# Squares and probability blocks summed elementwise, and tile 0's tap and scratch stores moved, in a streaming encoder layer

## The chip, the cores and the metric

One launch on the 8 cores of one Trainium2 chip. Each core runs the same program on one prompt stream of 8192 frames and two running sample streams of 16 frames. The metric is the device time of the slowest core in microseconds. The engines are TensorE (PE, with its weight loads as PEld), VectorE (DVE), ScalarE (ACT), GpSimd (POOL) and SyncE (SP, which here issues DMAs). DMAs that cast float32 to bfloat16 are issued from POOL's queue, all others from SP's.

## The reference, cut to what matters

One layer of width 1024 with a convolution and a gated recurrence in one branch, windowed attention with 8 heads of 128 in the other, and a convolutional feed-forward block:

```python
def rms_norm(x, g):
    r = lax.rsqrt(jnp.mean(xf * xf, axis=-1, keepdims=True) + EPS)
    return (xf * r * g).astype(x.dtype)

h = rms_norm(x, p['norm_mix_g'])
u, q, k, v, gl = jnp.split(h @ p['w_in'], SPLITS, axis=-1)
u, new_rnn_conv = causal_dwconv(u, rnn_conv_prev, ...)      # width 4
y_rnn, new_h = rglru(u, rnn_h_prev, ...)                    # gates, scan
q, k = rms_norm(q, ...), rms_norm(k, ...)                   # per head
p = jnp.exp(s - mx); denom = jnp.sum(p, axis=-1) + jnp.exp(sink - mx)
y_attn = einsum(p / denom, v)                               # window of 3 chunks of 64 frames
mixed = g_rnn * (y_rnn @ w_rnn_proj) + g_attn * (y_attn @ w_attn_proj)
x = x + mixed @ w_out
h2 = rms_norm(x, p['norm_ffn_g'])
a, b = jnp.split(h2 @ w_up, 2, axis=-1)
a, new_ffn_conv = causal_dwconv(a, ffn_conv_prev, ...)      # width 3
x = x + (gelu(a) * b) @ w_down
```

## The kernel before, in words

Activations lie transposed, channels on the partitions. A core's prompt is cut into 16 tiles of 512 frames (stream "p"); the two sample streams, 32 frames in all (stream "s"), ride along with tile 0. A tile has a front and a back. `front(t)`: `n1` (the first norm), then units U (conv and recurrence of 128 channels), Q and K (a head's projection and norm), V, and A (attention of 128 frames and four heads). `back(t)`: `mid` (gates and the two branch projections), `outp` (output projection, residual and the second norm's squares), `up` (22 pairs of feed-forward blocks with the width-3 conv) and `down`. The front of tile t is issued beside the back of tile t-1.

Nothing is ordered by hand: every operation is recorded with an engine, the buffers that it reads and writes, an estimated duration and a due time `P.v` (in tiles). A planner (`Prog.schedule`) then simulates the engines, always takes the operation with the smallest due time that could start, hands out buffers from pools, and so fixes the order on each engine and queue. On the chip each engine goes through its list in that order and waits on semaphores. Pools have a number of buffers and a cap for a class: PSUM has 8 banks with at most 4 for B (backs), 3 for F (fronts) and 3 for G (short ones: norm sums, gate products, scores, denominators); the `lt` pool has 5 buffers, at most 3 for F and 3 for B.

Weights: a ring of 11 buffers, each holding one block of 1024 x 128. In tile 0 `weight` loads a block from the float32 input with a casting DMA on POOL's queue and stores the bfloat16 block to a scratch tensor (`wsc`) with a DMA on SP's queue; this store waits on SP for its load. In the tiles after that the block comes from the scratch, by SP. There are 118 blocks of 1024 rows (numbers 50 and up belong to `outp`, `up` and `down`) and 8 short ones ("third", for `down`).

A norm (`norm_begin`, `norm_part`, `norm_end`) squares the 8 channel blocks on ACT (L699) and sums over partitions and blocks with 8 matmuls against a matrix of ones (L701) into one PSUM bank, taken at the first of these and freed after L708; then come Ln and Exp on ACT and 8 scalings on DVE (L713). An attention unit has two probability blocks of 128 keys x 512 (four heads, 128 queries), one only in the first unit of each head group of tile 0. The denominator is a ones-matmul over each (L927), the values another matmul over each (L932). `conv` multiplies the product in PSUM by the newest tap on ACT (L723), adds the history of the tile before to the first 2 or 3 columns (L726, on POOL, on DVE for tile 0), and adds the other taps on DVE (L730).

Of the kernel before, what the change touches and what calls it, by code (L numbers as in the profile page):

```python
# [9 lines left out]
AF = mybir.ActivationFunctionType  # L10
# [413 lines left out]
def t_pe(n):
    return max(n / 2400.0, 0.058) + 0.003


def build_program(T):
# [37 lines left out]
    P = Prog(nc)  # L466
# [44 lines left out]
    pt_s = P.sbuf("pt_s", [128, 2, 64], BF16)  # L511
    banks = [P.psum(f"ps{i}", [128, 512], F32) for i in range(8)]

    PS = Pool("ps", [b[:, :] for b in banks], caps={"B": 4, "F": 3, "G": 3})
    RING = Pool("ring", [ring[:, i, :] for i in range(NRING)], 
                dsems={q: [P.dsem(f"{q}ring{i}") for i in range(NRING)] for q in ("sp", "pool")})
    FS = Pool("fs", [(fset[:, i], ucb_t[:, i, :]) for i in range(2)])
    SQ = Pool("sq", [sq_t[:, i, :] for i in range(3)])
    LT = Pool("lt", [lt_t[:, i, :] for i in range(5)], caps={"F": 3, "B": 3})
    TT = Pool("tt", [tt_t[:, i, :] for i in range(7)])  # L520
    MB = Pool("mb", [mb_t[:, i, :] for i in range(4)])
    PT = Pool("pt", [pT[:, i, :] for i in range(4)])
# [12 lines left out]
    def sbf(pool, s):  # L535
        return Buf(SMALL[pool.name] if s.id == "s" else pool)
# [80 lines left out]
    def weight(ti, blk, third=False):  # L617
        buf = Buf(RING)
        n = 768 if third else 1024
        src = w3_d if third else wb_d  # L620
        sc = wsc3 if third else wsc
        key = ("w3" if third else "w", blk)
        v0 = P.v
        P.v = v0 - 0.04
        if ti == 0:
            P.dma(lambda e: e.dma_start(out=buf.t[:, 0:n], in_=src[blk, :, :]), None, reads=XG, writes=[buf], queue="pool", nbytes=128 * n * 4,
                  ringload=True)
            ds = d_wst[wst_n[0] % 8]
            wst_n[0] += 1
            P.v = v0  # L630
            P.dma(lambda e: e.dma_start(out=sc[blk, :, :], in_=buf.t[:, 0:n]), ds, reads=[buf], writes=[key], nbytes=128 * n * 2)
        else:
            P.dma(lambda e: e.dma_start(out=buf.t[:, 0:n], in_=sc[blk, :, :]), None, reads=[key], writes=[buf], nbytes=128 * n * 2,
                  ringload=True)
        P.v = v0
        return buf
# [52 lines left out]
        s.k = lambda g: kTs[:, g, :]  # L689
        return s  # L690

    def norm_begin(s):
        s.nps = Buf(PS, "G")

    def norm_part(s, m):
        W = s.W
        sqb = sbf(SQ, s)
        nps = s.nps
        P.add("act", lambda e: e.activation(out=sqb.t[:, 0:W], in_=s.x(m), func=AF.Square), reads=[s.xk(m)], writes=[sqb],  # L699
              dur=t_act(W))  # L700
        P.add("pe", lambda e: e.matmul(nps.t[:, 0:W], lhsT=onesb[:, :], rhs=sqb.t[:, 0:W], start=(m == 0), stop=(m == 7)),  # L701
              reads=[sqb, "onesb"], writes=[nps], dur=t_pe(W))

    def norm_end(s, pg, dst, dkeys):
# [15 lines left out]
    def conv(ps, acc, acckey, s, ntap, wcol, bcol, hc, hckey, hal, halkeys):  # L720
        W, L = s.W, s.L
        nh = ntap - 1
        P.add("act", lambda e: e.activation(out=acc()[:, 0:W], in_=ps.t[:, 0:W], func=AF.Identity, bias=bcol, scale=wcol(ntap - 1)),  # L723
              reads=[ps] + DVK, writes=[acckey], dur=t_act(W, 2))
        if s.id == "s" or s.t > 0:
            P.add("dve" if s.t == 0 else "pool", lambda e: e.tensor_tensor(  # L726
                out=segv(acc()[:, 0:W], s)[:, :, 0:nh], in0=segv(acc()[:, 0:W], s)[:, :, 0:nh], in1=hc, op=ALU.add),
                reads=[acckey, hckey], writes=[acckey], dur=0.2)
        for k in range(1, ntap):
            P.add("dve", lambda e, k=k: e.scalar_tensor_tensor(  # L730
                out=segv(acc()[:, 0:W], s)[:, :, k:L], in0=segv(ps.t[:, 0:W], s)[:, :, 0:L - k], scalar=wcol(ntap - 1 - k),
                in1=segv(acc()[:, 0:W], s)[:, :, k:L], op0=ALU.mult, op1=ALU.add),
                reads=[ps, acckey] + DVK, writes=[acckey], dur=t_dve(W) + 0.05)
        P.add("dve", lambda e: e.tensor_copy(out=hal, in_=segv(ps.t[:, 0:W], s)[:, :, L - nh:L]), reads=[ps], writes=halkeys,
              dur=0.17)
# [44 lines left out]


    def n1(s):
        norm_begin(s)
        for m in range(8):
            norm_part(s, m)
        norm_end(s, P_GM, s.ha, s.hak)
# [108 lines left out]
    def att_unit(s, g, j, first):  # L895
        if s.id == "p":
            c0, nq = j * 128, 128
            kbs = []
            if not (first and j == 0):
                kbs.append((0, kT[:, g, j * 128:(j + 1) * 128], [("kprev",) if j == 0 else ("kp", g)], vb[:, j, g, :], ("vb", j), 128))  # L900
            kbs.append((1, kT[:, g, (j + 1) * 128:(j + 2) * 128], [("kp", g)], vb[:, j + 1, g, :], ("vb", j + 1), 128))
        else:
            c0, nq = j * 16, 16
            kbs = [(0, kTc[:, j, g, :], ["kTc"], vc[:, j, g, :], "vc", 128),
                   (1, kTs[:, g, c0:c0 + 16], [("ks", g)], vbs[0:16, j, g, :], ("vbs", j), 16)]
        N = 4 * nq
        qk = [("ya" + s.id, g, j)]
        pts = []
        for (kb, kv_, kk, vv, vk, nk) in kbs:
            sp_ = Buf(PS, "G")  # L910
            pt = sbf(PT, s)
            sb = sbf(LT, s)
            P.add("pe", lambda e, sp_=sp_, kv_=kv_, nk=nk: e.matmul(sp_.t[0:nk, 0:N], lhsT=kv_, rhs=s.yat[:, 4 * g:4 * g + 4, c0:c0 + nq],  # L913
                                                                    start=True, stop=True),
                  reads=kk + qk, writes=[sp_, sb, pt], dur=t_pe(N))
            P.add("dve", lambda e, sp_=sp_, sb=sb, nk=nk, kb=kb: e.tensor_tensor(  # L916
                out=sb.t[0:nk, 0:N].rearrange("p (h q) -> p h q", h=4), in0=sp_.t[0:nk, 0:N].rearrange("p (h q) -> p h q", h=4),
                in1=btab[0:nk, kb, 4 * g:4 * g + 4, 0:nq], op=ALU.add), reads=[sp_, "btab"], writes=[sb], dur=t_dve(N))
# [334 lines left out]
```

How the kernel before makes its waits and increments, by code:

```python
        def emit(name, e, tail=False):  # L354
            for op in streams.get(name, []):
                for sem, val in op.waits:
                    e.wait_ge(sem, val)
                ins = None
                for fn in op.fns:
                    ins = fn(e)
                if op.is_dma:
                    ins.then_inc(op.dsem.sem, 16)
                elif op.needs_sig:
                    ins.then_inc(eng_sems[name], 1)
            if tail:
                for sem, val in finals:
                    e.wait_ge(sem, val)
```

## Time and profile before

| | |
|---|---|
| three runs, us | 3974.52, 3982.32, 4207.09; median 3982.32 |
| the profiled execution's own time | 3986.18 us |
| its span, slowest core (core 4) | 3984.6 us |
| spans of the 8 cores | 3971.7 to 3984.6 us |
| mean granted TensorE clock of the cores | 0.986 to 0.989 |
| busy: PE / DVE / ACT / POOL | 97% / 63% / 71% / 5% |

The profile is one execution, seen on its slowest core. Busy shares are over the span; the windows below give them by stage. PE's matmuls overlap in the pipeline, so the mean duration of one (some 380 ns for 512 columns) is not the interval at which they follow one another. L numbers are lines of the kernel before.

### The profile page before, as it was taken

How to read it: one execution, taken by the hardware profiler on the slowest of the kernel's cores; microseconds unless marked ns; L12 is line 12 of the kernel's file. 1: busy time of each engine (PE TensorE's matmuls, PEld its weight loads, DVE VectorE, ACT ScalarE, POOL GpSimd, SP SyncE). 2: the span in 40 equal slices, each digit the busy share in tenths (PEclk: the TensorE clock that was granted, in tenths of full speed). 3: DMA queues.
4: the chain of work that ended last, by engine and by line, in shares of the span. 5: the costliest groups of instructions: out<-in, count | busy, mean ns of one | idle time of the engine just before them, and what ended most of it. 6: DMA issues, size and time to landing. Idle time of an engine off the chain costs nothing.

```text
span 3984.6 us, 65039 instructions; the slowest of 8 cores (3971.7 to 3984.6 us)
## 1 busy us (share of the span) xinstructions
PE 3846.6 (97%) x18520; PEld 1780.6 (45%) x18892; DVE 2496.1 (63%) x4576; ACT 2827.6 (71%) x4650; POOL 212.2 (5%) x752
## 2 busy tenths in 40 slices
PE   5788999999999999999999999999999999999989
PEld 2344444444444444444444444444444444444434
DVE  5656476574756757576575756757475675757634
ACT  6767577686867768586786867768586776858642
POOL 2111100000000000000000000000000000000000
PEclk8899999999999999999999999999999999999999
DMA  8599845546454554545546455554646555565544
GB/s 181 98 192 196 224 138 154 162 139 184 136 180 140 146 172 137 182 138 171 147 137 186 134 180 139 155 161 139 184 136 181 139 141 179 135 181 140 154 133 141
DMA packets 325196, 626.70 MB, mean 157 GB/s; under 512 B 36784, under 2 KB 55376, under 8 KB 320720
## 3 DMA queue, kind: packets, MB, share of 16 engines
q1 hardware_dynamic: 305984, 588.68, 50.3%
q0 software_dynamic: 18864, 33.82, 6.0%
q8 instruction: 164, 2.69, 0.3%
q14 instruction: 184, 1.51, 0.1%
HBM read 589.54 MB, written 67.09 MB: 165 GB/s over the span
## 4 chain that ended last, share of the span: by engine, by line
PE 91%; DMA 3%; issue 2%; DVE 2%; ACT 1%; SPq 0%; DVEq 0%; ACTq 0%; POOLq 0%; POOL 0%
PE ps L643 83%; PE ps L883 1%; PE ps L701 1%; PE ps L927 1%; PE ps L932 1%; PE ps L913 1%; PE ps L804 1%; DMA ring<-wb 1%; PE ps L849 1%; DMA ring<-wsc 1%; DMA xt<-xp 0%; DVE tt L730 0%; DMA wsc<-ring 0%; DMA yp<-xt 0%; DVE hTb L713 0%
## 5 line engine op out<-in xcount | busy, mean ns | idle before, releaser
L643 PE MATMUL ps<-hTb,ring 128*128 128x512 bf16 x5550 | 1270.1, 380 | 17.5 <-DVE hTb L713 8.2
L643 PE MATMUL ps<-hTa,ring 128*128 128x512 bf16 x4240 | 1006.8, 383 | 35.0 <-DMA ring<-wsc 20.1
L643 PEld LDWEIGHTS ps<-hTb,ring 128*128 128x128 bf16 x5632 | 549.5, 98 | 673.2 <-issue 20.4
L643 PEld LDWEIGHTS ps<-hTa,ring 128*128 128x128 bf16 x4352 | 426.5, 99 | 546.8 <-issue 52.6
L643 PE MATMUL ps<-actb,ring 128*128 128x512 bf16 x2750 | 625.3, 379 | 3.7 <-issue 0.2
L730 DVE SCALAR_TENSOR_TENSOR tt<-ps,prm_s,tt 128x511 f32<-128x511 f32 x704 | 522.9, 745 | 47.8 <-POOL tt L726 23.8
L643 PEld LDWEIGHTS ps<-actb,ring 128*128 128x128 bf16 x2816 | 275.6, 98 | 332.4 <-issue 1.6
L965 ACT ACTIVATE tt<-ps,dv 128x512 f32<-128x512 f32 x256 | 174.0, 680 | 290.2 <-PE ps L643 289.4
L723 ACT ACTIVATE tt<-ps,prm_s 128x512 f32<-128x512 f32 x352 | 271.0, 771 | 121.2 <-PE ps L643 107.8
L1034 DVE TENSOR_TENSOR actb<-ps,tt 128x512 bf16<-128x512 f32 x352 | 239.9, 685 | 169.6 <-PE ps L643 165.7
L806 ACT ACTIVATE fset<-ps,dv 128x512 f32<-128x512 f32 x248 | 157.2, 684 | 195.1 <-PE ps L804 194.6
L730 DVE SCALAR_TENSOR_TENSOR fset<-ps,prm_s,fset 128x511 f32<-128x511 f32 x372 | 276.8, 744 | 29.0 <-POOL fset L726 16.9
L977 DVE TENSOR_TENSOR mq<-ps,tt 128x512 bf16<-128x512 f32 x128 | 87.1, 690 | 280.2 <-ACT tt L969 206.9
L1050 DVE TENSOR_TENSOR xt<-ps,xt 128x512 f32<-128x512 f32 x128 | 88.3, 690 | 247.2 <-PE ps L643 247.2
L643 PE MATMUL ps<-yr,ring 128*128 128x512 bf16 x1006 | 233.9, 380 | 1.0
L643 PE MATMUL ps<-mq,ring 128*128 128x512 bf16 x993 | 229.1, 380 | 3.2 <-DVE mq L987 1.6
L643 PE MATMUL ps<-ya,ring 128*128 128x512 bf16 x992 | 230.4, 379 | 1.8
L1030 ACT ACTIVATE tt<-tt 128x512 f32<-128x512 f32 x352 | 210.1, 623 | 21.2 <-DVE tt L730 18.2
L699 ACT ACTIVATE sq<-xt 128x512 bf16<-128x512 f32 x256 | 154.5, 623 | 69.3 <-DVE xt L999 23.4
L984 DVE TENSOR_TENSOR mb<-ps,tt 128x512 bf16<-128x512 f32 x128 | 88.3, 690 | 149.2 <-ACT tt L969 57.8
L1030 ACT ACT_TABLE_LOAD x139 | 178.3, 1283 | 3.1 <-DVE tt L730 0.6
L916 DVE TENSOR_TENSOR lt<-ps,btab 128x512 f32<-128x512 f32 x254 | 168.1, 683 | 16.8 <-PE ps L913 16.3
(184 smaller groups left out, 4471.5 us busy)
## 6 DMA issues: line engine op xcount, KB each, us to landing
ring<-wsc SPq DMA_DIRECT2D x1770, 256.0 KB, 2.7
xt<-xp SPq DMA_DIRECT2D x64, 512.0 KB, 6.1
yp<-xt SPq DMA_DIRECT2D x32, 1024.0 KB, 5.3
ring<-wb POOLq DMA_DIRECT2D x118, 256.0 KB, 7.3
wsc<-ring SPq DMA_DIRECT2D x118, 256.0 KB, 6.9
ring<-wsc SPq DMA_DIRECT2D x120, 192.0 KB, 2.5
ring<-w POOLq DMA_DIRECT2D x8, 192.0 KB, 7.2
wsc<-ring SPq DMA_DIRECT2D x8, 192.0 KB, 6.7
```

The lines of the kernel that those rows point to most:

```text
L643: fns.append(lambda e, kc=kc: e.matmul(pbuf.t[:, 0:W], lhsT=wbuf.t[:, kc * 128:(kc + 1) * 128], rhs=rhs(k0 + kc), start=start and kc == 0, ...
L699: P.add("act", lambda e: e.activation(out=sqb.t[:, 0:W], in_=s.x(m), func=AF.Square), reads=[s.xk(m)], writes=[sqb], dur=t_act(W))
L723: P.add("act", lambda e: e.activation(out=acc()[:, 0:W], in_=ps.t[:, 0:W], func=AF.Identity, bias=bcol, scale=wcol(ntap - 1)), reads=[ps] ...
L730: P.add("dve", lambda e, k=k: e.scalar_tensor_tensor(out=segv(acc()[:, 0:W], s)[:, :, k:L], in0=segv(ps.t[:, 0:W], s)[:, :, 0:L - k], scal ...
L806: P.add("act", lambda e, pg=pg, col=col, dvc=dvc: e.activation(out=fs.t[0][:, col, 0:W], in_=pg.t[:, 0:W], func=AF.Exp, scale=-1.0, bias=d ...
L916: P.add("dve", lambda e, sp_=sp_, sb=sb, nk=nk, kb=kb: e.tensor_tensor(out=sb.t[0:nk, 0:N].rearrange("p (h q) -> p h q", h=4), in0=sp_.t[0 ...
L965: P.add("act", lambda e, g=g, ps=ps, half=half, m=m, W=W: e.activation(out=g.t[:, 0:W], in_=ps.t[:, 0:W], func=AF.Exp, bias=dv[:, DV_NBG + ...
L977: P.add("dve", lambda e, g=g, ps=ps, s=s, m=m, W=W: e.tensor_tensor(out=s.mq(m), in0=ps.t[:, 0:W], in1=g.t[:, 0:W], op=ALU.mult), reads=[g ...
L984: P.add("dve", lambda e, g=g, ps=ps, mb=mb, W=W: e.tensor_tensor(out=mb.t[:, 0:W], in0=ps.t[:, 0:W], in1=g.t[:, 0:W], op=ALU.mult), reads= ...
L1030: P.add("act", lambda e, g=g, W=W: e.activation(out=g.t[:, 0:W], in_=g.t[:, 0:W], func=AF.Gelu), reads=[g], writes=[g], dur=t_act(W), tset ...
L1034: P.add("dve", lambda e, g=g, ps=ps, s=s, i=i, W=W: e.tensor_tensor(out=s.ac(i), in0=ps.t[:, 0:W], in1=g.t[:, 0:W], op=ALU.mult), reads=[g ...
L1050: P.add("dve", lambda e, s=s, ps=ps, m=m: e.tensor_tensor(out=s.x(m), in0=ps.t[:, 0:s.W], in1=s.x(m), op=ALU.add), reads=[ps, s.xk(m)], wr ...
```

## The change

Four edits, and the planner orders everything anew.

1. Norms: `norm_begin` gets a number `nsum` and an accumulator from the `lt` pool. Square 0 is written to it in float32 by ACT; squares 1 to nsum-2 are added to it on POOL; square nsum-1 is added with a bfloat16 result, and this goes through the ones-matmul. Squares from nsum on have a matmul each as before. `n1` uses 8 for tiles 1 to 15 and 1 (as before) for tile 0; `outp` uses 6 in every tile.
2. Attention of the prompt: where there are two probability blocks, DVE adds them (bfloat16, into a buffer of the `mb` pool) and one ones-matmul sums the result.
3. Width-4 conv of tile 0 (both streams): the newest tap by a DVE `tensor_scalar` in place of ACT.
4. Of the blocks from 50 on and the 8 short ones, every fourth and fifth (by number modulo 5) isn't stored to the scratch in tile 0, but in tile 1 or 2. Until then it is loaded from the float32 input by POOL's queue. That is 14 blocks for tile 1 and 14 for tile 2, of 126.

The caps of F and G on PSUM go from 3 to 4, that of F on `lt` from 3 to 4. The planner's estimate for a matmul changes by under 1 ns at 512 columns; for an add on POOL it reckons 0.15 + 0.0018 us an element.

```diff
+def t_pool(n):
+    return 0.15 + n * 0.0018
...
-    return max(n / 2400.0, 0.058) + 0.003
+    return max(n / 2370.0, 0.061)
...
-    PS = Pool("ps", [b[:, :] for b in banks], caps={"B": 4, "F": 3, "G": 3})
+    PS = Pool("ps", [b[:, :] for b in banks], caps={"B": 4, "F": 4, "G": 4})
...
-    LT = Pool("lt", [lt_t[:, i, :] for i in range(5)], caps={"F": 3, "B": 3})
+    LT = Pool("lt", [lt_t[:, i, :] for i in range(5)], caps={"F": 4, "B": 3})
...
-        if ti == 0:
+        when = 0 if (blk < 50 and not third) else (0, 0, 0, 1, 2)[blk % 5]
+        if ti <= when:
             P.dma(lambda e: e.dma_start(out=buf.t[:, 0:n], in_=src[blk, :, :]), None, ..., queue="pool", ...)
-            ds = d_wst[wst_n[0] % 8]
...
+            if ti == when:
+                ds = d_wst[wst_n[0] % 8]
...
+                P.dma(lambda e: e.dma_start(out=sc[blk, :, :], in_=buf.t[:, 0:n]), ds, reads=[buf], writes=[key], ...)
...
-    def norm_begin(s):
+    def norm_begin(s, nsum):
         s.nps = Buf(PS, "G")
+        s.nsum = nsum
+        s.nacc = sbf(LT, s)
...
+        nps, acc = s.nps, s.nacc
+        last = s.nsum - 1
+        if m == 0 and last > 0:
+            P.add("act", lambda e: e.activation(out=acc.t[:, 0:W], in_=s.x(0), func=AF.Square), ...)
+            return
...
+        if m < last:
+            P.add("pool", lambda e: e.tensor_tensor(out=acc.t[:, 0:W], in0=acc.t[:, 0:W], in1=sqb.t[:, 0:W], op=ALU.add), ...)
+            return
+        if m == last and last > 0:
+            P.add("pool", lambda e: e.tensor_tensor(out=sqb.t[:, 0:W], in0=acc.t[:, 0:W], in1=sqb.t[:, 0:W], op=ALU.add), ...)
+        P.add("pe", lambda e: e.matmul(nps.t[:, 0:W], lhsT=onesb[:, :], rhs=sqb.t[:, 0:W], start=(m == last), stop=(m == 7)), ...)
...
+        if s.t == 0 and ntap == 4:
+            P.add("dve", lambda e: e.tensor_scalar(out=acc()[:, 0:W], in0=ps.t[:, 0:W], scalar1=wcol(ntap - 1), scalar2=bcol,
+                                                   op0=ALU.mult, op1=ALU.add), reads=[ps] + DVK, writes=[acckey], dur=t_dve(W))
+        else:
+            P.add("act", lambda e: e.activation(out=acc()[:, 0:W], in_=ps.t[:, 0:W], func=AF.Identity, ...)
...
-        norm_begin(s)
+        norm_begin(s, 8 if s.t > 0 else 1)
...
+        if s.id == "p" and len(pts) == 2:
+            pd = Buf(MB)
+            P.add("dve", lambda e: e.tensor_tensor(out=pd.t[:, 0:N], in0=pts[0][0].t[:, 0:N], in1=pts[1][0].t[:, 0:N], op=ALU.add), ...)
+            dsrc = [(pd, 128)]
+        else:
+            dsrc = [(pt, nk) for (pt, vv, vk, nk) in pts]
...
-            norm_begin(s)
+            norm_begin(s, 6)
```

## Rows read from the trace of the kernel before

**Rows 1.** The page's head and its first part: busy us, share, instructions.
```profile
span 3984.6 us, 65039 instructions; the slowest of 8 cores (3971.7 to 3984.6 us)
...
PE 3846.6 (97%) x18520; PEld 1780.6 (45%) x18892; DVE 2496.1 (63%) x4576; ACT 2827.6 (71%) x4650; POOL 212.2 (5%) x752
```
**Rows 2.** Busy us by engine in four windows: length, engines, PE clock, DMA share, GB/s.
```profile
22.00:160.00 138.00, 84.13 (x456) 37.25 (x466) 88.45 (x251) 106.35 (x277) 16.87 (x39) 0.78 0.62 131
160.00:255.00 95.00, 84.19 (x614) 41.80 (x625) 39.81 (x98) 56.56 (x138) 17.25 (x34) 0.94 0.90 183
255.00:460.00 205.00, 181.96 (x1287) 89.11 (x1310) 134.94 (x335) 143.21 (x250) 38.60 (x80) 0.95 0.92 203
460.00:3830.00 3370.00, 3353.39 (x15541) 1549.24 (x15853) 2152.03 (x3748) 2472.30 (x3904) 122.70 (x553) 1.00 0.54 156
```
**Rows 3.** Waits of PE from 460 us on: total us, times, longest.
```profile
PE ps L643 <- DVE hTb L713: 7.2, 1, 7.2
PE ps L643 <- DVE mq L987: 1.6, 1, 1.6
```
**Rows 4.** Waits of PE (166 to 456 us) and of SP's queue (160 to 460).
```profile
PE ps L643 <- DMA ring<-wsc: 20.1, 5, 10.3
...
SPq L357 <- DMA ring<-wb: 189.3, 77, 16.5
...
SPq L357 <- DMA kso<-ck: 8.2, 1, 8.2
```
**Rows 5.** Groups by line and shape: busy us, mean ns of one; idle before.
```profile
L999 DVE TENSOR_TENSOR xt<-ps,xt 128x512 f32<-128x512 f32 x128 | 88.3, 690 | 98.4 <-PE ps L643 97.4 <-PE ps L701 1.0
...
L699 ACT ACTIVATE sq<-xt 128x512 bf16<-128x512 f32 x256 | 154.5, 623 | 69.3 <-DVE xt L999 23.4 <-PE ps L701 20.5 <-DMA xt<-xp 17.4
...
L723 ACT ACTIVATE fset<-ps,prm_s 128x512 f32<-128x512 f32 x124 | 96.0, 774 | 63.7 <-PE ps L643 61.6
...
L987 DVE TENSOR_TENSOR mq<-mq,mb 128x512 bf16<-128x512 bf16 x128 | 54.4, 425 | 12.2 <-DVE mb L984 1.4
...
L701 PEld LDWEIGHTS ps<-sq,onesb 128*128 128x128 bf16 x256 | 25.2, 98 | 45.1 <-issue 23.6
...
L927 PEld LDWEIGHTS ps<-pT,onesb 128*128 128x128 bf16 x254 | 24.6, 98 | 36.1 <-issue 7.7
...
L723 ACT ACTIVATE actb<-ps,prm_s 128x32 f32<-128x32 f32 x8 | 2.9, 364 | 0.0
...
L999 DVE TENSOR_TENSOR xss<-ps,xss 128x32 f32<-128x32 f32 x8 | 1.5, 184 | 7.0 <-PE ps L643 7.0
```
**Rows 6.** The same view, POOL's instructions.
```profile
L1118 POOL COPY vb<-vb 128x256 bf16<-128x256 bf16 x15 | 9.4, 627 | 83.9 <-PE ps L932 73.0 <-ACT vb L886 10.9
...
L757 POOL TENSOR_TENSOR hcu<-hcu,hct 128x16 f32<-128x16 f32 x17 | 4.3, 254 | 2.2
...
L761 POOL TENSOR_TENSOR hcu<-hcu,hct 128x8 f32<-128x8 f32 x17 | 4.1, 239 | 2.2
...
L578 POOL IOTA actb<- 128x2048 f32 x1 | 1.9, 1917 | 0.4 <-POOLq L431 0.4
```
**Rows 7.** Timeline around one tile's first norm.
```profile
718.92 1.14 ACT L699 ACTIVATE sq<-xt 128x512 bf16<-128x512 f32 x2
...
719.76 0.59 PE L701 MATMUL ps<-sq,onesb 128*128 128x512 bf16 x2
```
**Rows 8.** Timeline of PE in tile 0's front: start, us, what.
```profile
65.29 0.58 PE L701 MATMUL ps<-sq,onesb 128*128 128x512 bf16 x1 [1.25 <-ACT sq L699]
...
116.63 0.38 PE L701 MATMUL ps<-sq,onesb 128*128 128x512 bf16 x1
```
**Rows 9.** Waits of all engines, 22 to 166 us.
```profile
ACT sq L847 <- PE ps L643: 15.3, 6, 7.7
```
**Rows 10.** DMA queues, 255 to 460 us: packets, MB, share of the 16 engines.
```profile
q0 software_dynamic: 9407, 16.58, 56.3%
q1 hardware_dynamic: 13009, 24.83, 35.3%
```

More of the change, by code:

```diff
@@ L624, in weight @@
         P.v = v0 - 0.04
-        if ti == 0:
+        when = 0 if (blk < 50 and not third) else (0, 0, 0, 1, 2)[blk % 5]
+        if ti <= when:
             P.dma(lambda e: e.dma_start(out=buf.t[:, 0:n], in_=src[blk, :, :]), None, reads=XG, writes=[buf], queue="pool", nbytes=128 * n * 4,
                   ringload=True)
-            ds = d_wst[wst_n[0] % 8]
-            wst_n[0] += 1
-            P.v = v0
-            P.dma(lambda e: e.dma_start(out=sc[blk, :, :], in_=buf.t[:, 0:n]), ds, reads=[buf], writes=[key], nbytes=128 * n * 2)
+            if ti == when:
+                ds = d_wst[wst_n[0] % 8]
+                wst_n[0] += 1
+                P.v = v0
+                P.dma(lambda e: e.dma_start(out=sc[blk, :, :], in_=buf.t[:, 0:n]), ds, reads=[buf], writes=[key], nbytes=128 * n * 2)
         else:
@@ L690, in sample @@
         return s
-    def norm_begin(s):
+    def norm_begin(s, nsum):
         s.nps = Buf(PS, "G")
+        s.nsum = nsum
+        s.nacc = sbf(LT, s)
     def norm_part(s, m):
         W = s.W
+        nps, acc = s.nps, s.nacc
+        last = s.nsum - 1
+        if m == 0 and last > 0:
+            P.add("act", lambda e: e.activation(out=acc.t[:, 0:W], in_=s.x(0), func=AF.Square), reads=[s.xk(0)], writes=[acc],
+                  dur=t_act(W))
+            return
         sqb = sbf(SQ, s)
-        nps = s.nps
         P.add("act", lambda e: e.activation(out=sqb.t[:, 0:W], in_=s.x(m), func=AF.Square), reads=[s.xk(m)], writes=[sqb],
               dur=t_act(W))
-        P.add("pe", lambda e: e.matmul(nps.t[:, 0:W], lhsT=onesb[:, :], rhs=sqb.t[:, 0:W], start=(m == 0), stop=(m == 7)),
+        if m < last:
+            P.add("pool", lambda e: e.tensor_tensor(out=acc.t[:, 0:W], in0=acc.t[:, 0:W], in1=sqb.t[:, 0:W], op=ALU.add),
+                  reads=[sqb, acc], writes=[acc], dur=t_pool(W))
+            return
+        if m == last and last > 0:
+            P.add("pool", lambda e: e.tensor_tensor(out=sqb.t[:, 0:W], in0=acc.t[:, 0:W], in1=sqb.t[:, 0:W], op=ALU.add),
+                  reads=[sqb, acc], writes=[sqb], dur=t_pool(W))
+        P.add("pe", lambda e: e.matmul(nps.t[:, 0:W], lhsT=onesb[:, :], rhs=sqb.t[:, 0:W], start=(m == last), stop=(m == 7)),
               reads=[sqb, "onesb"], writes=[nps], dur=t_pe(W))
@@ L722, in conv @@
         nh = ntap - 1
-        P.add("act", lambda e: e.activation(out=acc()[:, 0:W], in_=ps.t[:, 0:W], func=AF.Identity, bias=bcol, scale=wcol(ntap - 1)),
-              reads=[ps] + DVK, writes=[acckey], dur=t_act(W, 2))
+        if s.t == 0 and ntap == 4:
+            P.add("dve", lambda e: e.tensor_scalar(out=acc()[:, 0:W], in0=ps.t[:, 0:W], scalar1=wcol(ntap - 1), scalar2=bcol,
+                                                   op0=ALU.mult, op1=ALU.add), reads=[ps] + DVK, writes=[acckey], dur=t_dve(W))
+        else:
+            P.add("act", lambda e: e.activation(out=acc()[:, 0:W], in_=ps.t[:, 0:W], func=AF.Identity, bias=bcol,
+                                                scale=wcol(ntap - 1)), reads=[ps] + DVK, writes=[acckey], dur=t_act(W, 2))
         if s.id == "s" or s.t > 0:
@@ L924, in att_unit @@
         lt = sbf(LT, s)
+        if s.id == "p" and len(pts) == 2:
+            pd = Buf(MB)
+            P.add("dve", lambda e: e.tensor_tensor(out=pd.t[:, 0:N], in0=pts[0][0].t[:, 0:N], in1=pts[1][0].t[:, 0:N], op=ALU.add),
+                  reads=[pts[0][0], pts[1][0]], writes=[pd], dur=t_dve2(N) + 0.1)
+            dsrc = [(pd, 128)]
+        else:
+            dsrc = [(pt, nk) for (pt, vv, vk, nk) in pts]
         fns = []
-        for i, (pt, vv, vk, nk) in enumerate(pts):
+        for i, (pt, nk) in enumerate(dsrc):
             fns.append(lambda e, pt=pt, nk=nk, i=i: e.matmul(den.t[:, 0:N], lhsT=onesb[0:nk, :], rhs=pt.t[0:nk, 0:N],
-                                                             start=(i == 0), stop=(i == len(pts) - 1)))
-        P.add("pe", fns, reads=[p[0] for p in pts] + ["onesb"], writes=[den, lt], dur=len(fns) * t_pe(N))
+                                                             start=(i == 0), stop=(i == len(dsrc) - 1)))
+        P.add("pe", fns, reads=[p[0] for p in dsrc] + ["onesb"], writes=[den, lt], dur=len(fns) * t_pe(N))
         fns = []
```

## The prediction

> **What bounds the kernel now.** I read the page's head and engine totals first: the eight cores span 3971.7 to 3984.6 us, so no core stands apart, and TensorE (PE) is busy 97% [rows 1]. A share over the whole span hides stages, so I cut the span into windows [rows 2]. From 460 to 3830 us PE is busy 3353.4 of 3370 us at clock 1.00: it works without a hole. ScalarE (ACT) is at 73%, VectorE (DVE) at 64%, GpSimd (POOL) at 4%. The two longest waits of PE behind 460 us are 7.2 and 1.6 us [rows 3], both in the last tile. In this stage a matmul taken off PE is worth its full issue interval, and work put on DVE or POOL is free until it makes PE wait.
>
> That interval comes from the same window [rows 2]: 15853 weight loads in 3370 us, one for each matmul. Of these 14 x 32 belong to `v_unit`, whose 256 columns I count as half. 3370 / (15405 + 224) = 0.2156 us for a 512-column matmul.
>
> The first 460 us are another regime. From 22 to 160 us (the front of tile 0) PE is busy 84 of 138 us at clock 0.78, ACT 106, DVE 88, DMA 0.62: a latency chain through ACT and DVE. From 160 to 460 us PE is busy 266 of 300 us while the DMA engines are at 0.90 to 0.92. What stops PE there are scratch loads, 20.1 us in 5 waits, and the SP queue that issues them spends 189 us waiting for cast loads, because a store at its head waits for its own load to land [rows 4].
>
> **The change, part by part.**
>
> *Matmuls removed.* The norm groups hold 256 weight loads (16 tiles x 2 norms x 8), the denominators 254 [rows 5]. `n1` goes from 8 to 1 for tiles 1 to 15: 15 x 7 = 105. `outp` goes from 8 to 3 (squares 5, 6, 7): 16 x 5 = 80, and 5 small ones. The denominator goes from 2 to 1 in 126 units (two of tile 0 had one block). Sum 311. The front of tile t runs beside the back of t-1, so 26 of them (`n1` of tile 1, `outp` of tile 0, 14 units of tiles 0 and 1) lie ahead of 460 us and 285 behind it: 285 x 0.2156 = **61.4 us**. The 26 lie in a stage with holes; of their 5.6 us I count **2**, since PE mostly waits there for something else.
>
> *Denominator adds on DVE.* 126 adds of two bf16 blocks, the shape of L987, 425 ns [rows 5]: 54 us over the span, 3.4 us a tile. DVE's 64% becomes 66%; nothing waits that PE can't work around, since the unit's value matmuls don't need the sum. Price 0; if DVE were full it would be the 54 us.
>
> *Squares summed on POOL.* 185 full adds (7 x 15 + 5 x 16). No row shows POOL adding 512 elements. From below: the iota writes 2048 elements in 1917 ns, so 0.48 us for 512. From above: the copy of 256 takes 627 ns, twice that for two inputs and twice for the length, 2.5 us. The nearest rows are POOL's own two-input adds, 254 ns for 16 and 239 ns for 8 elements: 1.9 ns an element, so 0.22 + 512 x 0.0019 = 1.2 us, which I take [rows 6]. The Trainium skill (GPSIMD Engine Reference, "Elementwise — side-by-side cycle accounting") gives 4497 ns for an add of 2048, a quarter of which is an estimate of 1.1 us; the sum would not differ. 185 x 1.2 = 222 us of a nearly idle engine. What counts is the tail. The instruction order is fixed by the planner, which reckons 1.07 us plus 0.11 us of hand-over for each add, and PE takes the norm's matmul as soon as it is due: two such matmuls start at 719.76, some 0.2 us after the first of the two squares that ACT began at 718.92 was done, at 623 ns each [rows 5, 7]. So an add that is slower than planned makes PE stand at L701, with all later matmuls behind it. At 1.2 us a chain of seven is 0.1 us late. With hand-overs, and a DVE instruction in the way now and then, I allow 0.2 us per norm for 29 norms, **6 us** lost; bounds 0 and 25. Queued on POOL behind a waiting add are the 2- and 3-column adds L726 of `conv` and, in tiles 1 and 2, cast loads; at most one add (1.2 us) each, inside DVE's 36% of free time.
>
> These rows give POOL's adds by themselves; they can't say whether POOL and DVE block each other. The Trainium skill (SBUF — State Buffer, "SBUF: two separate sides") says that they share a port pair as an exclusive lock, and that a DVE instruction with two SBUF inputs and a POOL one that reads SBUF exclude each other for a whole instruction. No run here shows it so far; it would act through the mechanism of the third rival.
>
> *First tap of tile 0 on DVE.* ACT loses 8 x 0.774 + 8 x 0.364 = 9.1 us, DVE gains 8 x 0.690 + 8 x 0.184 = 7.0 us (L999 reads PSUM at the same shapes), and 2.6 us of denominator adds [rows 5]. In the 138 us of that stage ACT falls from 106 to 97, DVE rises from 88 to 98 [rows 2].
>
> *Banks.* The norm accumulator of tile 1's `n1` takes a G bank at 65.29 us and is still being added to at 116.63 us [rows 8]: for 51 us the front of tile 0 has two of three G banks. After the change it is taken for the last matmul alone, and F and G go to 4. That matters in that stage, where ACT stands 15.3 us for the matmul in front of L847 [rows 9]. Floor of the stage is 98 us of DVE. At the share that ACT has now (77%), 97 us of ACT take 126 us. I take **11 us** gained; bounds 4 lost (DVE's queue takes over) and 25 gained.
>
> *Stores moved.* 28 of 126 scratch stores leave tile 0, all of blocks 50 and up. From 255 to 460 us the hardware queue moves 24.83 MB in 35.3% of 205 us [rows 10], so a 0.262 MB store costs 0.76 us of the 16 engines and 28 cost 21 us; each is also one wait less at SP's head. PE has 23 us of holes in this stage [rows 2]; 10.3 us of them come behind the cache copies `kso`, for which SP waits 8.2 us before it issues `vso` and which stay [rows 4]. I take **8 us**; bounds 3 lost and 18 gained. In exchange tiles 1 and 2 have 28 + 14 cast loads in place of scratch loads. 57 full and 8 short cast loads take 56.3% of 205 us, 1.8 us of DMA time for a full one [rows 10], 1.0 us more than a scratch load, plus the stores: 39 us in tile 1, 25 in tile 2, in a tile of 237 us (some 1100 matmuls) where DMA stands at 0.54 [rows 2]. Hidden by the ring of 11 buffers, some 19 us of matmuls; price 0. If the ring ran dry PE would stand for a landing once or twice, at most the 10.3 us of the longest such wait [rows 4].
>
> **Sum** against the profiled execution's own 3986.2 us (span 3984.6): -61.4 - 2 + 6 - 11 - 8 = -76.4, so **3910 us**. The median shown is 3982.3, 0.1% lower; against it this is -1.8%.
>
> **Rivals.**
> *The front opens wider.* With four G banks ACT and DVE overlap to their floors: 25 + 18 us in place of 11 + 8, and 3 us less lost, gives 3884. For it: ACT idles 32 us there. Against: DVE gets as full as ACT.
> *Only the matmuls count.* DVE takes what ACT gives up, and SP still stands behind cast loads: the 19 us don't come, 3929.
> *The port or a slow tail.* POOL adds and DVE's two-input instructions (L713, L822, L827, L833, L987) exclude each other. If each norm then stands 1.2 us longer, 29 x 1.2 = 35 us: 3945. Against: the 7-add chains run beside `mid`, where DVE mostly reads PSUM.
> *Slower.* Place: L701 in `n1`. At 2.5 us an add (the upper bound) it runs 1.3 us over the plan, seven in a chain 9.2 us, 14 tiles 129 us; `outp`, paced by its matmuls, some 2 us x 15 = 30. 3910 + 153 = 4063. From 1.8 us an add it eats the whole gain. Against: the rows of POOL's own adds.
> *The change doesn't shorten PE.* ACT's stretches of dense work (the front beside `up`) become the bound, and PE idles for 50 of the 61 us: 3960. Against: its mean there rises from 73% to 75% only.
>
> **How the numbers follow.** Forecast 0.45, front wider 0.22, matmuls only 0.17, port 0.11, PE not shorter 0.03, slower 0.02. The likeliest is 3910. The range goes from the wide front to the port case: 3880 to 3943. Two per cent, about what a measurement of this kernel can tell from no change, puts the line at 3902.7 against the median shown: the wide front lies below it, and of the forecast's own band (3895 to 3925) about a quarter. Faster 0.34, same 0.64, slower 0.02.
>
> **What would show it.** Behind 460 us: weight loads fewer by 285, still one per 0.2156 us, PE busy above 99%. Waits of L701 for POOL: near 0.2 us a norm; over 1 us says port or slow add, which POOL's mean per add then tells apart. The front of tile 0 should end near 149 us in place of 160, and tile 0's back near 441 in place of 460. Wrong would be: holes in PE between 460 and 3830 us, an add over 1.5 us, or a first stage that hasn't moved.

## The result, and the profile after

The changed kernel took 3919.15 (the profiled execution), 3926.95, 3931.16 and 3928.70 us, the kernel before 3974.52 and 3982.32 us in the same rounds: ratio 0.9869, 95% interval 0.9838 to 0.9901, some 52 us less. Between the two profiled executions it is 3986.18 to 3919.15, 67 us. Runs in which the cores of one die were held at a lower clock are left out, and of the runs n1 only, squares left out and four banks alone below (3962.51, 3932.41 and 3983.80 us), in which some cores of one die stood at a clock of 0.976 to 0.984, the marks and steady tiles are read and not the times.

The page of the changed kernel, its head and first part:
```profile
span 3917.5 us, 65207 instructions; the slowest of 8 cores (3899.3 to 3917.5 us)
...
PE 3779.3 (96%) x18209; PEld 1746.1 (45%) x18576; DVE 2591.8 (66%) x4718; ACT 2808.4 (72%) x4636; POOL 464.6 (12%) x984
```
The windows of the changed kernel, cut as in [rows 2] but for the last end:
```profile
22.00:160.00 138.00, 91.53 (x511) 40.65 (x520) 99.73 (x280) 100.24 (x271) 21.89 (x43) 0.83 0.66 137
160.00:255.00 95.00, 88.28 (x666) 44.89 (x677) 57.08 (x124) 68.01 (x158) 34.27 (x54) 0.99 1.00 206
255.00:460.00 205.00, 189.66 (x1303) 91.96 (x1328) 132.30 (x325) 147.16 (x248) 43.64 (x79) 0.98 0.86 187
460.00:3760.00 3300.00, 3263.98 (x15090) 1503.85 (x15395) 2219.30 (x3839) 2441.67 (x3872) 342.12 (x756) 1.00 0.55 159
```
The first window ends at 160 us in both, though the front of the changed kernel is over at 145.3 (below). Each front up to its own end, before and then changed:
```profile
22.00:159.04 137.04, 83.17 (x453) 36.85 (x463) 87.77 (x249) 105.39 (x274) 16.87 (x39) 0.78 0.63 132
22.00:145.34 123.34, 77.98 (x429) 34.37 (x436) 88.25 (x248) 88.06 (x239) 19.11 (x39) 0.81 0.70 146
```
ACT and DVE are level at 88 us each: ACT has 17 us less work there, where 9 were forecast, and DVE as much as before, where 10 more were forecast. In part this is work that moved: of tile 1's first norm, 6 of 8 squares on ACT (0.62 us each) and all 8 scalings on DVE (0.75 us each) now come behind the front's end. Behind 460 us PE is busy 98.9% of the time, not the 99.5% of before: it has holes now. Where they are, the waits of PE from 460 to 3760 us say:
```profile
PE ps L649 <- DVE hTb L733: 11.1, 14, 1.0
PE ps L649 <- DVE ya L974: 4.8, 13, 0.6
PE ps L721 <- POOL sq L719: 1.9, 4, 0.7
PE ps L958 <- DVE mb L951: 1.5, 2, 1.0
```
Before, this stage had no such wait: the two of [rows 3] lie in the last tile. The largest comes once in every tile, is 0.78 us long, and stands in front of the up projection's first matmul (`hTb`), not at the norm's matmul L721 where the prediction looked for it.

**Where the time came from.** A mark that both kernels have is the first matmul of `mid` in each tile, the one that reads `yr`. From the timeline of PE, first the kernel before (its slowest core), then the changed one (its slowest core): tile 0, tile 1, and two neighbouring steady tiles of the changed one.
```profile
159.04 2.52 PE L643 MATMUL ps<-yr,ring 128*128 128x512 bf16 x8
...
464.82 3.62 PE L643 MATMUL ps<-yr,ring 128*128 128x512 bf16 x16
```
```profile
145.34 2.83 PE L649 MATMUL ps<-yr,ring 128*128 128x512 bf16 x8
...
434.00 3.62 PE L649 MATMUL ps<-yr,ring 128*128 128x512 bf16 x16
...
2547.02 3.62 PE L649 MATMUL ps<-yr,ring 128*128 128x512 bf16 x15
...
2781.09 3.62 PE L649 MATMUL ps<-yr,ring 128*128 128x512 bf16 x15
```
From the 16 marks of the slowest core, a budget of the two profiled executions:
```
stretch                              before    after   change   forecast
start to mid of tile 0                159.0    145.3    -13.7   -11
to mid of tile 1                      305.8    288.7    -17.1   -10 (stores 8, matmuls ahead 2)
14 tiles, mid of 1 to mid of 15      3319.0   3284.2    -34.8   -54 (280 x 0.2156 = 60.4, less 6)
rest, to PE's last matmul             194.8    193.1     -1.7    -1
```
A steady tile went from 237.0 to 234.1 us. With 20 matmuls fewer (7 of `n1`, 5 of `outp`, 8 denominators) it should take 237.0 - 20 x 0.2156 = 232.7 us: 1.4 us a tile are lost, and more in the first tiles (236.8 and 235.6 us in tiles 1 and 2). The first 430 us gave more than forecast in this execution; in a second profiled one of the same kernel (3927.07 us) its slowest core reaches tile 1's mark at 445.4 us, so 19 us of gain there in place of 31. In the mean of the eight cores this mark moves from 457.0 to 427.2 us, and to 431.5 in the second execution: 25 to 30 us. The steady tiles are 234.1 us in both.

POOL's new adds, and DVE's groups that changed, by line and shape:
```profile
L715 POOL TENSOR_TENSOR lt<-lt,sq 128x512 f32<-128x512 f32 x154 | 180.0, 1169 | 624.3 <-ACT sq L712 617.4 <-POOL lt L715 0.4 <-ACT tt L996 0.2
...
L719 POOL TENSOR_TENSOR sq<-lt,sq 128x512 bf16<-128x512 f32 x31 | 35.9, 1157 | 5.7 <-POOL lt L715 1.8 <-ACT sq L712 0.8 <-ACT tt L996 0.6
```
```profile
L857 DVE TENSOR_TENSOR_SCAN fset<-fset,st 128x512 f32<-128x512 f32 x124 | 174.3, 1406 | 4.7
...
L846 DVE SCALAR_TENSOR_TENSOR fset<-fset 128x512 f32<-128x512 f32 x124 | 104.3, 841 | 42.2 <-ACT fset L844 37.5 <-ACT actb L834 2.8
...
L951 DVE TENSOR_TENSOR mb<-pT 128x512 bf16<-128x512 bf16 x126 | 60.1, 477 | 17.0 <-ACT pT L943 16.6 <-issue 0.3
...
L744 DVE TENSOR_SCALAR fset<-ps,prm_s 128x512 f32<-128x512 f32 x4 | 3.2, 808 | 3.8 <-PE ps L649 2.7 <-PE ps L828 1.0
```
An add of 512 elements takes 1.17 us (1.2 was worked out). The same two DVE groups took 1278 and 685 ns before:
```profile
L833 DVE TENSOR_TENSOR_SCAN fset<-fset,st 128x512 f32<-128x512 f32 x124 | 158.5, 1278 | 4.0 <-DVE fset L827 0.5
...
L822 DVE SCALAR_TENSOR_TENSOR fset<-fset 128x512 f32<-128x512 f32 x124 | 84.9, 685 | 41.5 <-ACT fset L820 27.9 <-ACT actb L810 13.3
```

**The chain in front of up.** The timeline of the changed kernel around tile 8 (start, us; a bracket is the idle time before it):
```profile
2145.99 5.13 PE L649 MATMUL ps<-mq,ring 128*128 128x512 bf16 x23
2151.17 1.91 PE L907 MATMUL ps<-wvs,hTa 128*128 128x256 bf16 x16
...
2152.19 1.15 POOL L719 TENSOR_TENSOR sq<-lt,sq 128x512 bf16<-128x512 f32 x1
...
2152.27 1.62 DVE L846 SCALAR_TENSOR_TENSOR fset<-fset 128x512 f32<-128x512 f32 x1
2152.91 1.89 PE L649 MATMUL ps<-hTa,ring 128*128 128x512 bf16 x8
2154.64 0.59 PE L721 MATMUL ps<-sq,onesb 128*128 128x512 bf16 x2
...
2155.12 0.63 ACT L712 ACTIVATE sq<-xt 128x512 bf16<-128x512 f32 x1 [0.23 <-PE ps L721]
...
2156.82 0.38 PE L721 MATMUL ps<-sq,onesb 128*128 128x512 bf16 x1
...
2159.89 5.38 DVE L733 SCALAR_TENSOR_TENSOR hTb<-xt,prm_s,lt 128x512 bf16<-128x512 f32 x8
...
2162.86 1.89 PE L649 MATMUL ps<-hTa,ring 128*128 128x512 bf16 x8
2165.53 1.24 PE L649 MATMUL ps<-hTb,ring 128*128 128x512 bf16 x5 [0.78 <-DVE hTb L733]
```
The first line holds the last matmuls of the output projection (`mq`). POOL's sum is done at 2153.34, but PE's fixed order has 8 matmuls of the key projection first, so the norm's matmuls start at 2154.64; the last square waits for one of them to release a square buffer, and its matmul comes at 2156.82. Then DVE makes the eight `hTb` tiles, until 2165.27, and up's first matmul starts at 2165.53. PE had run dry 0.78 us earlier. In the kernel before:
```profile
2196.89 1.89 PE L643 MATMUL ps<-mq,ring 128*128 128x512 bf16 x8
...
2201.02 0.59 PE L701 MATMUL ps<-sq,onesb 128*128 128x512 bf16 x2
...
2207.57 2.07 DVE L713 SCALAR_TENSOR_TENSOR hTb<-xt,prm_s,lt 128x512 bf16<-128x512 f32 x3
...
2210.53 0.38 PE L849 MATMUL ps<-sq,onesb 128*128 128x512 bf16 x1
2210.75 0.59 PE L643 MATMUL ps<-hTb,ring 128*128 128x512 bf16 x2
```
There `hTb` was ready at 2209.64, 1.11 us before PE came for it.

### The profile page after: what moved, and what is told of

Same layout as the page of the kernel before. It is cut to its first block, busy times and chain, and to the rows that moved or that the text cites. A ratio compares the mean times of both kernels' runs of the same rounds, so it can differ in the third digit from the quotient of the medians.

```text
span 3917.5 us, 65207 instructions; the slowest of 8 cores (3899.3 to 3917.5 us)
## 1 busy us (share of the span) xinstructions
PE 3779.3 (96%) x18209; PEld 1746.1 (45%) x18576; DVE 2591.8 (66%) x4718; ACT 2808.4 (72%) x4636; POOL 464.6 (12%) x984
## 4 chain that ended last, share of the span: by engine, by line
PE 85%; DVE 5%; DMA 4%; ACT 3%; issue 3%; POOL 0%; SPq 0%; DVEq 0%; ACTq 0%; POOLq 0%
PE ps L649 78%; DVE hTb L733 2%; DMA xt<-xp 2%; PE ps L907 1%; PE ps L828 1%; PE ps L963 1%; PE ps L937 1%; DMA yp<-xt 1%; DMA ring<-wb 1%; PE ps L958 1%; DMA ring<-wsc 1%; PE ps L873 1%; DVE fset L754 0%; ACT L970 0%; PE ps L721 0%
## 5 line engine op out<-in xcount | busy, mean ns | idle before, releaser
L715 POOL TENSOR_TENSOR lt<-lt,sq 128x512 f32<-128x512 f32 x154 | 180.0, 1169 | 624.3 <-ACT sq L712 617.4
L1061 ACT ACTIVATE tt<-tt 128x512 f32<-128x512 f32 x352 | 205.6, 622 | 18.3 <-DVE tt L754 13.3
L750 POOL TENSOR_TENSOR tt<-tt,hcf 128x2 f32<-128x2 f32 x330 | 76.2, 231 | 1186.9 <-ACT tt L747 1186.5
L1015 DVE TENSOR_TENSOR mb<-ps,tt 128x512 bf16<-128x512 f32 x128 | 88.3, 690 | 176.8 <-ACT tt L1000 92.4
L943 ACT ACTIVATE pT<-lt 128x512 bf16<-128x512 f32 x254 | 155.9, 623 | 41.8 <-DVE lt L940 38.3
```

Of the source, the lines that this page charges most:

```text
L715: P.add("pool", lambda e: e.tensor_tensor(out=acc.t[:, 0:W], in0=acc.t[:, 0:W], in1=sqb.t[:, 0:W], op=ALU.add), reads=[sqb, acc], writes=[ ...
L1015: P.add("dve", lambda e, g=g, ps=ps, mb=mb, W=W: e.tensor_tensor(out=mb.t[:, 0:W], in0=ps.t[:, 0:W], in1=g.t[:, 0:W], op=ALU.mult), reads= ...
L1061: P.add("act", lambda e, g=g, W=W: e.activation(out=g.t[:, 0:W], in_=g.t[:, 0:W], func=AF.Gelu), reads=[g], writes=[g], dur=t_act(W), tset ...
```

## The experiments

Theory F in the expectations: the lost time is in the instruction order, which no longer has work for PE while the norm behind the output projection ends. Theory P: POOL's adds cost it, by being late or by locking the port that they share with DVE. Each of the first eight rests on one execution; "after" is the changed kernel. A steady tile is the distance of two marks in undisturbed tiles; sums by count use 0.2156 us a matmul. Every edit makes the planner order everything anew, so what an edit is worth below is its worth together with its order.

**n1 only.** The norm behind the output projection keeps its eight matmuls.
```
-            norm_begin(s, 6)
+            norm_begin(s, 1)
```


> The changed kernel, but the second norm has its 8 matmuls back and no adds on POOL in outp; n1's adds stay. In the changed kernel a steady tile takes 234.1 to 234.7 us where the matmul count asks for 237.0 - 20 x 0.2156 = 232.7; its holes are 0.78 us before up, 0.3 to 0.6 behind an attention unit and 0.5 at L721 in some tiles. Theory P (POOL: slow adds and the port): the hole before up closes because outp's adds are gone; a tile takes 237.0 - 15 x 0.2156 + 0.5 = 234.2, and DVE's scan and the step before it, which went from 1.28 to 1.41 and from 0.69 to 0.84 us, go back to 1.28 and 0.69 if outp's adds collided with them. Theory F (filler: without outp's own matmuls the order has nothing for PE while the norm's scalings run on DVE): the hole closes too, 234.2 us; F says nothing of the scan. Both: the outp part of the change is worth nothing, since 1.08 us of matmuls is won and some 0.8 to 1.1 lost.

A steady tile took 234.2 us, and in the changed kernel 234.1: five matmuls of 0.2156 us taken out of `outp` had bought 0.1 us, as both theories expected. The waits of PE from 460 us no longer hold the one in front of up, except in the last tile:
```profile
PE ps L649 <- DVE hTb L733: 7.2, 1, 7.2
PE ps L649 <- DVE ya L974: 3.5, 13, 0.3
```
So the hole belongs to the `outp` part of the change.

**Squares left out.** The additions on POOL in `outp` are left out (that norm then sums only squares 5, 6 and 7); its three matmuls stay.
```
+            if s.nsum == 6:
+                return
...
-        if m == last and last > 0:
+        if m == last and last > 0 and s.nsum != 6:
```


> The changed kernel with outp's adds on POOL left out while its matmuls stay at three: the squares 0 to 4 don't enter the second norm. Theory P: no adds, no late norm, so the hole before up closes and a steady tile takes 232.7 + 0.5 = 233.2 us; scan back at 1.28 us. Theory F: the hole stays at 0.4 to 0.8 us, a tile takes 233.7 to 234.2 us, whatever the scan does.

233.6 us, and PE's waits of 460 to 3900 us read:
```profile
PE ps L649 <- DVE hTb L735: 11.3, 15, 7.2
```
Without the 7.2 of the last tile that is 4.1 us in 14 waits, 0.29 each in place of 0.78. Theory P expected 233.2 us and no hole, theory F 233.7 to 234.2 and a hole of 0.4 to 0.8: neither came as expected. So both theories have a share of it: POOL's tail makes 0.5 us of the hole and 0.5 us of the tile, the rest is there with no add in `outp` at all. L846 is back at 685 ns in this run and in n1 only: it was `outp`'s adds that stood in its way.

**A later plan.** The planner is told that an add takes 0.18 us longer, so that it orders PE's work for that.
```
-    return 0.15 + n * 0.0018
+    return 0.33 + n * 0.0018
```


> The changed kernel with the planner's estimate of an add on POOL raised by 0.18 us, to 1.25 us (L715 measured 1.17). Nothing else changes. Theory P: the order leaves POOL more time, so both the waits of L721 for POOL (0.5 us in 6 of 14 tiles) and the hole before up (0.78) shrink; a tile takes 233.3 us. Theory F: the waits of L721 close, the hole before up stays at 0.7 to 0.8; a tile takes 234.0 to 234.3 us.

3916.69 us, a steady tile 234.1, and in front of up again 11.1 us (18.3 less the 7.2 of the last tile). That is what theory F expected (theory P: 233.3): the planner's price for an add, which was too low, is not the cause.

**Two denominators.** The elementwise sum of the probability blocks is undone.
```
-        if s.id == "p" and len(pts) == 2:
+        if False:
```


> The changed kernel with the denominator summed by two matmuls again (no add on DVE). If the edit is worth its matmuls (8 x 0.2156 = 1.7 us a tile) a steady tile takes 236.1 us. If the added step on DVE delays PE (the holes behind an attention unit, 0.3 to 0.6 us, go away without it) it takes 235.6. If it had gained nothing, 234.4, as in the changed kernel.

3952.40 us; a steady tile 235.4. The edit is worth 1.3 of its 8 x 0.2156 = 1.7 us, at 126 adds of 477 ns on DVE. PE's waits behind a `ya` unit, 4.8 us in 13 with the adds, are gone in this run, as was expected if the added step on DVE delays PE; they make most of the 0.4 us.

**Stores back in tile 0.**
```
-        when = 0 if (blk < 50 and not third) else (0, 0, 0, 1, 2)[blk % 5]
+        when = 0
```


> The changed kernel with all scratch stores in tile 0 again. Marks: the first matmul of mid in tile 0 (before 159.0 us, changed 145.3) and in tile 1 (464.8 and 434.0; the stretch between them 305.8 and 288.7). Stores theory: tile 0's mark stays at 145, the stretch grows back by the 8 us that the prediction gave the stores, or by all of the 17 us that were gained: 297 to 306. Rival (the stretch was gained by banks and fewer matmuls): it stays within 3 us of 289.

3924.84 us, inside the 3919 to 3931 of after. PE's waits for scratch loads (`ring<-wsc`) in tile 0 are 8.5 us in the mean of the eight cores, after 3.9 and 5.7 in its two profiles, before 14.9. The way from tile 0's mark to tile 1's is 292.9 us in that mean, after 283.8 and 287.3, before 297.9. (The slowest cores alone can't tell: 299.0 here, after 288.7 and 298.6.) In exchange tiles 1 and 2 together took 469.5 us in the mean, after 474.6 and 473.1. The move gains 6 to 9 us in tile 0 and gives back 4 to 5.

**The tap on ACT**, **three banks**, and **four banks alone** (in the kernel before):
```
-        if s.t == 0 and ntap == 4:
+        if False:
```
```
-    PS = Pool("ps", [b[:, :] for b in banks], caps={"B": 4, "F": 4, "G": 4})
+    PS = Pool("ps", [b[:, :] for b in banks], caps={"B": 4, "F": 3, "G": 3})
```
(the second with `LT`'s F at 4; the third makes the opposite edit, and F 4 in `LT`, in the kernel before)

> The changed kernel with the first tap of tile 0 on ACT again. Tap theory: tile 0's mark goes from 145 back to 155 to 159 us. Banks theory: it stays at 145 to 149.

> The changed kernel with the PSUM caps of F and G at 3 as before (the one on lt stays at 4). Banks theory: tile 0's mark goes from 145 back to 152 to 159 us. Tap theory: it stays at 145 to 148. The freed bank of n1 (one matmul in place of eight) would show as a mark between. In the steady tiles, fewer banks: 234 to 235 us a tile.

> The kernel before with the caps alone: F and G at 4 banks, F at 4 of lt. Banks theory: tile 0's mark falls from 159 to 146 to 152 us, with the eight-matmul norm still holding a bank. Tap theory: 157 to 160. A steady tile stays at 237.0 us, since it has no hole to close, or gets a hole of its own (up to 0.5 us) from the new order.

The first two took 3944.07 and 3941.75 us. Tile 0's mark, mean of the eight cores:
```
before 159.1   four banks alone 146.3   three banks 152.4   tap on ACT 148.3   after 143.5 (again 144.2)
```
The eight other kernels with the whole front lie at 142.0 to 144.5. By this mark the tap is worth 4.8 us and the banks 8.9 beside the rest, 12.8 by themselves (with the cap on `lt`), and the banks theory named all three marks rightly. But part of it is work that moved. All 8 scalings of tile 1's first norm lie ahead of the mark in before and three banks, and behind it in after, tap on ACT and four banks alone. Tile 1's mark has that work ahead of it in every kernel; mean of the eight cores:
```
before 457.0   four banks alone 436.9   three banks 444.8   tap on ACT 445.1   after 427.2 (again 431.5)
```
So the caps alone give 20 us of the 25 to 30, with the eight-matmul norm still holding its bank and a steady tile still at 237.0 us. Taken out of the whole, the banks and the tap cost 13 to 18 us each: these terms do not add. With the tap on ACT the waits for scratch loads are at 14.5 us again, although the stores have moved.

**Three orders with the hole filled**, with the changed kernel itself timed beside them. In the first, four squares summed in `outp` in place of six, and up due later; in the second, seven squares, and the V and K work spread further; in the third, four squares, the same spread, and the query work from 0.385.
```
-            norm_begin(s, 6)                     # first, third: 4; second: 7
-                    (0.368, 0.384, [("V", 0),    # second, third: (0.37, 0.4, [
-        up(t, ss, t + 0.385, t + 0.795)          # first: t + 0.41
```


> The norm behind the output projection sums only four of its squares on POOL (five matmuls in place of three, two more than in the changed kernel), and the up projection is due later in the tile (0.41 in place of 0.385). By count a steady tile has 18 matmuls fewer than before: 237.0 - 18 x 0.2156 = 233.1 us. Theory F (the lost 1.4 us a tile are holes that the order itself leaves, because the matmuls taken out had been PE's filler between the output projection and up): the 0.78 us wait in front of up is gone and a steady tile takes 233.1 to 233.5 us, shorter than the 234.1 of the changed kernel although it has two matmuls more; time 8 to 15 us under the changed kernel. Theory P (POOL's adds themselves cost PE that time, by the shared port or by lateness): with three of ten adds fewer, at most 0.5 us of the 1.4 come back, two matmuls more cost 0.4, so 234.0 to 234.3 and no difference in time.

> The norm behind the output projection sums seven squares on POOL (two matmuls, one fewer than the changed kernel, and one add more), and the V and K work is due over 0.37 to 0.40 of the tile in place of 0.368 to 0.384, so that it lies between the output projection and up. By count a steady tile takes 237.0 - 21 x 0.2156 = 232.5 us. Theory F: most of the wait in front of up is filled, 232.7 to 233.5 us, time 8 to 18 us under the changed kernel. Theory P: one add more on POOL and no filler effect, 233.9 to 234.6 us and no gain in time.

> As the first of this set, but filled in the other way: four squares summed on POOL behind the output projection, V and K work due over 0.37 to 0.40, and the query work from 0.385 in place of 0.39. By count 233.1 us a steady tile. Theory F: 233.1 to 233.6 us, time 7 to 14 us under the changed kernel. Theory P: 234.0 to 234.3 us, no difference in time.

> The changed kernel itself, on the same chip and in the same rounds, so that the others can be set against it: ratio to the kernel before 0.984 to 0.990, steady tiles 234.1 us, a wait of some 0.78 us of PE in front of up in each. Theory P and theory F expect the same here.

```
kernel               runs, us                      ratio to before          steady tile   by count
four, later up       3911.90  3916.89  3913.42     0.9834 (0.9815, 0.9854)  233.1         233.1
seven, spread        3911.31  3913.25              0.9830 (0.9806, 0.9854)  232.9         232.5
four, spread         3917.69                       one run                  233.1         233.1
changed kernel       3927.07                       one run                  234.1         232.7
```
(The steady tile is the value that most tiles behind the eighth have; on the slowest core of the third kernel, where they scatter, they take 233.3 to 234.5, and 233.1 is that of another core.) With two matmuls more than the changed kernel the first order is quicker by 1.0 us a tile, and it is at its count: all of the 1.4 us is back. On its slowest core the waits behind `ya` units are gone too, though it keeps the denominator's adds. Its marks and its work in front of up, from PE's timeline:
```profile
2162.34 3.40 PE L649 MATMUL ps<-hTa,ring 128*128 128x512 bf16 x15
2165.58 3.62 PE L649 MATMUL ps<-hTb,ring 128*128 128x512 bf16 x16
...
2544.04 3.62 PE L649 MATMUL ps<-yr,ring 128*128 128x512 bf16 x16
...
2777.18 3.62 PE L649 MATMUL ps<-yr,ring 128*128 128x512 bf16 x16
```
No idle time stands in front of `hTb`. The second order is the one that tells most, for it has more adds on POOL than the changed kernel (170 of L715 where there were 154) and the same lock on DVE:
```profile
L857 DVE TENSOR_TENSOR_SCAN fset<-fset,st 128x512 f32<-128x512 f32 x124 | 174.6, 1408 | 4.8
...
L846 DVE SCALAR_TENSOR_TENSOR fset<-fset 128x512 f32<-128x512 f32 x124 | 104.6, 844 | 40.9 <-ACT fset L844 37.9 <-ACT actb L834 1.1
```
and still loses only 0.4 us a tile, of which 0.3 are waits behind `ya` units (3.8 us in 13). The same chain at tile 8 of each kernel, in us from the moment when PE goes on to the matmul behind the output projection's last:
```
                       norm's last   hTb ready   PE done with its   wait or lead
                       matmul                    other work
before                   2.6           11.0        12.1               1.1 ahead
after                    5.9           14.3        13.8               0.78 wait
squares left out         4.1           13.8        13.8               0.29 wait
four, later up           4.3           12.7        15.6               2.8 ahead
seven, spread            4.6           11.9        13.2               1.3 ahead
```
(The norm's last matmul is given by its start. Where PE does not wait, the third column is up's start, and the lead is counted from `hTb` ready to it; where PE waits, 0.26 us of hand-over lie between `hTb` ready and up's start and belong to the wait.) The change put the norm's end and `hTb` 3.3 us later and PE's other work lasts only 1.7 us longer; an order that places the norm's matmuls sooner, or up later, leaves no hole in front of up. Theory P fails as the main cause. Theory F holds, but for its words: what went was not so much PE's filler as the lead of the chain.

The five runs of the changed kernel and the five of the first two orders do not overlap: 3919 to 3931 us against 3911 to 3917, means of 3926.6 and 3913.4; only one of the first five was taken beside the second five. The intervals of the ratios do overlap, so the gain of some 13 us rests on the tiles as much as on the totals. All three orders lose 12 to 18 us in tiles 1 and 2 of their slowest core (239.9 and 238.1 us in the first; 237.8 and 234.7 on another of its cores). Cast loads run there; whether they are the cause was not tried in these orders.

## Why the prediction was right and where it was wrong

**The time.** 3910 us was forecast for the profiled execution, which took 3919.15, inside the forecast's own band of 3895 to 3925; the other runs, to 3931, are inside the range. The gain is 1.3% by the ratio above, where 1.8% was forecast. That the time came so close is in part luck: the 14 steady tiles gave 20 us less than forecast, and the first stage 10 us more in that execution.

**The step that failed** is "I allow 0.2 us per norm for 29 norms, 6 us lost". It looked for the loss at L721, as lateness of POOL's last add. There it measured 1.9 us in 4 waits, less than allowed. But 14 tiles lost 25.6 us (60.4 - 34.8). Of these 11.1 stand in front of up, where the norm's result is used, so that with L721 the norms cost 13.0 us, twice what was allowed. Another 4.8 stand in front of matmuls behind a `ya` unit and 1.5 at L958, which waits for the denominator's sum: 6.3 us for a term that was priced at 0. The 6 us that remain are in no group of waits that I can name, and their cause stays open. The prediction had asked only whether the norm's matmuls wait for their squares, and not when the norm's result is due. The trace of before had the answer, though the prediction showed no row of it: `hTb` was ready 1.1 us before PE needed it, and the changed kernel's norm ends 3.3 us later. In the order that the planner fixed, PE's other work lasted only 1.7 us longer; three other orders closed that hole. The prediction's own signs of being wrong named it: PE is busy 98.9% behind 460 us, not above 99%, with holes.

**By parts.** The count (311 weight loads fewer; 71 of L721's and 128 of L958's are left) and the interval were right: the order without a hole stands at 233.1 us, 237.0 - 18 x 0.2156. POOL's add was right, 1.17 us. The adds for the denominators were priced at 0 and cost 0.4 of 1.7 us a tile in the changed kernel's order. The front's 11 us measured 13.7 in the profiled execution and 15.6 in the mean of the cores, part of it work that moved behind the mark. The caps alone give most of the first stage; the prediction's other reason, that the norm held a G bank, is not needed for that, since four banks alone keep the norm as it was. DVE's first tap took 808 ns, not 690. Tile 0's back, 10 forecast, gave 17.1 in one profile; 8 for the stores is inside the 6 to 9 measured, and the price of 0 for the cast loads in tiles 1 and 2 was 4 to 5 us too low. So the first stage gave 25 to 30 us in the mean of the cores against 21 (19 and 31 on the slowest).

**The rivals.** The port rival saw the mechanism: DVE's L846 and L857 became 156 and 128 ns longer, 35 us of DVE over 124 of each. But DVE has 34% of free time, and the second order shows PE nearly at its count with these DVE groups just as long. "Slower" did not come, since an add takes 1.17 us and not 2.5. "Matmuls only" is refuted by the front, "PE not shorter" by the steady tiles. The wide front asked for 43 us in the first stage; 25 to 30 came.

## What to carry to other kernels

When work leaves a saturated engine, ask for each result that now comes by another way how long before its use it was ready: that lead (1.1 us here), and not the busy share of the helping engine, is the delay that the chain can take without cost. A wait then shows up at the consumer, far from the edit. If the count of instructions has fallen and the period has not fallen by as much, list the holes in one period, and move the consumer or its neighbours before giving up the edit.

## What the runs showed of the hardware

POOL's add and a DVE instruction with two SBUF inputs exclude each other: at 2152.27 an L846 that takes 685 ns alone took 1.62 us beside an add that ended at 2153.34, and ended 0.55 us after it. On this core all 29 L846 that began beside an add ended 0.55 us behind its end, and all 26 scans L857 1.08 us; two adds that began beside a scan took 1.96 us and ended 0.95 us behind it. The 33 L1030 that began beside an add, with one input in PSUM, took 692 ns, and 681 alone. A cast with one SBUF input (L862, 415 ns alone) is held as well: the 14 that began beside an add ended 0.28 us behind it. The scan L857 went from 1278 to 1406 ns in the mean, and in n1 only, where the second norm has no adds, L846 stood at 684 and L857 at 1317. The Trainium skill (SBUF — State Buffer, "SBUF: two separate sides") says that the two hold a shared port pair as an exclusive lock for a whole instruction; the trace agrees. The second order shows that on an engine with free time it can cost PE nearly nothing.

TensorE's granted clock, in these rows a mean over stretches at its two levels (1.2 and 2.4 GHz), was 0.78 of full speed in the front before, with PE busy for 83.2 of 137.0 us, and 0.81 in the changed kernel's, with 78.0 of 123.3. From 160 to 255 us it was 0.94 and 0.99, with PE busy for 84.2 and 88.3 us; this window begins 1 us behind the front's end before and 15 us behind it in the changed kernel. Part of the first stage's gain may be this; how much was not separated.
